# Two of four weight sums by an adding DMA, token sums in the phase ahead, and seven products from the second pair of FFN 2 to 4

**Trace summary.** The page is one execution under the profiler, slowest core; times in us unless marked ns, Lnnn a source line. Parts: engine busy times, 40 slices in busy tenths (PEclk is TensorE's granted clock), DMA queues, the critical chain, the costliest instruction groups (busy, mean ns, idle before and its releaser), DMA issues.

```text
span 2173.9 us, 40698 instructions
## 1 busy us (share of the span) xinstructions
PE 2146.8 (99%) x16360; PEld 2124.8 (98%) x16360; DVE 1521.3 (70%) x2361; ACT 942.5 (43%) x1495; POOL 46.9 (2%) x51
## 2 busy tenths in 40 slices
PE   8999999999999999999999999999999999999997
PEld 8999999999999999999999999999999999999997
DVE  6898657585555798838669984763676557988385
ACT  5435435453434344525444452544322444445253
POOL 0000000001100000000000000000021100000000
PEclk9999999999999999999999999999999999999999
DMA  5222312233332232222323222232122322223222
GB/s 189 78 88 95 109 68 87 90 104 125 106 119 81 78 98 87 89 86 90 105 68 98 87 97 97 76 99 91 56 86 95 103 90 76 88 89 105 78 87 73
DMA packets 72577, 201.57 MB, mean 93 GB/s; under 512 B 7268, under 2 KB 26980, under 8 KB 72448
## 3 DMA queue, kind: packets, MB, share of 16 engines
q1 hardware_dynamic: 72448, 199.80, 28.0%
HBM read 187.82 MB, written 11.95 MB: 92 GB/s over the span
## 4 chain that ended last, share of the span: by engine, by line
PE 95%; DVE 3%; ACT 1%; issue 1%; DMA 0%; POOL 0%; SPq 0%; DVEq 0%; POOLq 0%
PE ps L480 51%; PE ps L537 33%; PE ps L758 5%; PE ps L609 1%; PE ps L789 1%; PE ps L778 1%; DVE w_lo L1806 1%; PE ps L792 0%; PE ps L808 0%; PE ps L618 0%; PE ps L801 0%; PE ps L802 0%; PE ps L632 0%; DMA x<-in_x 0%; DVE x L2618 0%
## 5 line engine op out<-in xcount | busy, mean ns | idle before, releaser
L480 PE MATMUL ps<-h_hi,w_hi 128*128 128x288 f32 x1616 | 347.2, 292 | 0.7 <-DVE w_lo L1791 0.7
L480 PE MATMUL ps<-h_lo,w_hi 128*128 128x288 f32 x1616 | 347.5, 292 | 0.0
L537 PE MATMUL ps<-th_hi,w_hi 128*128 128x288 f32 x1088 | 320.2, 294 | 2.6 <-ACT scratch L1228 2.6
L537 PE MATMUL ps<-th_lo,w_hi 128*128 128x288 f32 x1088 | 320.9, 295 | 0.0
L537 PE MATMUL ps<-th_hi,w_lo 128*128 128x288 f32 x1088 | 319.8, 294 | 0.0
L480 PE MATMUL ps<-h_hi,w_lo 128*128 128x288 f32 x1360 | 290.2, 292 | 0.0
L480 PE MATMUL ps<-xn_hi,w_hi 128*128 128x288 f32 x1152 | 258.3, 299 | 10.1 <-DVE w_lo L1791 9.0
L1791 DVE TENSOR_TENSOR w_lo<-raw,w_hi 128x1024 fp32r<-128x1024 f32 x196 | 234.0, 1230 | 38.9 <-ACT w_hi L1194 37.3
L480 PEld LDWEIGHTS ps<-h_hi,w_hi 128*128 128x128 f32 x1616 | 259.2, 187 | 0.9 <-DVE w_lo L1791 0.9
L480 PEld LDWEIGHTS ps<-h_lo,w_hi 128*128 128x128 f32 x1616 | 259.3, 187 | 0.3
L480 PE MATMUL ps<-xn_hi,w_lo 128*128 128x288 f32 x1152 | 252.7, 294 | 0.0
(11 more groups left out here) (282 smaller groups left out, 3928.8 us busy)
## 6 DMA issues: line engine op xcount, KB each, us to landing
raw<-in_w_gate SPq DMA_DIRECT2D x88, 512.0 KB, 3.4
raw<-in_w_up SPq DMA_DIRECT2D x88, 512.0 KB, 4.0
raw<-in_w_down SPq DMA_DIRECT2D x64, 512.0 KB, 3.5
raw<-in_w_mix SPq DMA_DIRECT2D x64, 512.0 KB, 4.1
raw<-in_w_down SPq DMA_DIRECT2D x32, 384.0 KB, 3.1
state_s<-in_state_c SPq DMA_DIRECT2D x4, 1024.0 KB, 7.6
out_c_s<-state_s SPq DMA_DIRECT2D x4, 1024.0 KB, 4.6
state_s<-in_state_g SPq DMA_DIRECT2D x4, 1024.0 KB, 6.4
```

Of the source, the lines that this page charges most:

```text
L480: ins = nc.tensor.matmul(o, a, b[:, c] if c is not None else b, start=first and j == 0, stop=last and j == 2)
L537: ins = nc.tensor.matmul(ps[:, bank, FIRST], left, b_, start=first and k == 0 and j == 0, stop=k == KT_X // 2 - 1 and j == 2, skip_group_c ...
```

**Old kernel.**

| | us |
|---|---|
| median of 3 runs | 2177.97 (2176.3 to 2178.09) |
| the profiled execution | 2175.82 |
| its span, first to last instruction | 2173.9 |
| TensorE busy in it | 2146.8 |
| VectorE busy | 1521.3 |
| ScalarE busy | 942.5 |
| GpSimd busy | 46.9 |

**Reference program.**

```
for l in range(2):
    x = x + 0.5 * swiglu(rmsnorm(x, norm_w[l, 0]), w_gate[l, 0], w_up[l, 0], w_down[l, 0])
    x = x + mixer(rmsnorm(x, norm_w[l, 1]))     # layer 0 mLSTM, layer 1 gated linear attention
    x = x + 0.5 * swiglu(rmsnorm(x, norm_w[l, 2]), w_gate[l, 1], w_up[l, 1], w_down[l, 1])
out = rmsnorm(x, final_norm_w)

def swiglu(x, w_gate, w_up, w_down):            # 1024 -> 2816 -> 1024
    return (silu(x @ w_gate) * (x @ w_up)) @ w_down
```

**Modification.** It has four parts.

1. **Weight sums.** Gate and up are stored as one tensor `w_gu` in order W12, W11, W21, W22 (odd gate, even gate, even up, odd up; half a block, 512 columns, each). For each seven-product pair SyncE loads W11 a second time (`s3_start`), and GpSimd issues a DMA that adds (W21, W22) from memory onto (W11, W21) in `raw`: this gives S3 = W11 + W21 and S1 = W21 + W22 in one transfer of 128x1024. The sign of the up half is turned, which the factors -0.5 and -1.0 later on make good. VectorE is left with S2 and S4. `bc`, which mixers use, moves into a part of `raw`.
2. **Products.** Their order is now W11, S3, S2, W12, S1, W22, S4; the first product is copied by ScalarE into the bank where W12 is then accumulated, and one more sum is left to TensorE's accumulation, so that `part` is done twice and not four times. SiLU, scaling and the row product read PSUM.
3. **Token sums ahead.** For FFNs 2, 3 and 4 they are formed for each pair of `x` tiles in `x_ready`, in the D or OUT phase ahead; the sums of squares (`feed_sums`, two matmuls) stand inside pair 0. With this all pairs but the first have seven products (`PLAIN = (5, 1, 1, 1)`): 80 pairs in all, not 68. FFN 1 keeps its five plain pairs.
4. **Bank order in D phases.** The two halves of the tokens are done one after the other, and not in turn, in the second block of pair 0 (groups 0 and 1, `by_bank`) or in pair 1 (group 2, `pair_by_half`).

```diff
+PLAIN = (5, 1, 1, 1)
...
+                sp.dma_start(raw_unit(half, S3_AT),
+                             io["w_gu"][bass.ds(m, 1), :, UNIT:2 * UNIT].rearrange("o p n -> p (o n)"))\
+                    .then_inc(s3_full[half], 16)
...
+                elif consumer:
+                    iteration(0, first_norm=True, seven=(1,))
+                    with pe.Fori(1, ph["pairs"] // 2) as i:
+                        iteration(i, seven=(0, 1))
+                elif ph["kind"] == "D":
+                    iteration(0, **(dict(by_bank=(0,)) if ph["k"] == KT_X else dict(by_half=(1,))))
+                    iteration(1)
...
+                act.wait_ge(product_done, 6 * w + 1)
+                product_copy(ps[:, 4 * half, FIRST], half)
+                unit_high(half, U_S1, raw_unit(half, S1_AT)).then_inc(unit_hi, 1)
...
+            def weight_sums(ffn):
+                for ph in PHASES:
+                    if ph["kind"] != "G" or ph["ffn"] != ffn:
+                        continue
+                    for m in range(ph["skip"], ph["pairs"]):
+                        i, half, pair = m // 2, m % 2, ph["base"] + m
+                        pool.wait_ge(raw_full[2 * half + 1], 8 * (pair - half) + 16)
+                        pool.wait_ge(s3_full[half], sums_at(ph, i, half))
+                        G.dma_start(raw[:, half, S3_AT:S1_AT + UNIT], io["w_gu"][ffn * (D_FF // P) + ph["k0"] + m, :,
+                                                                                2 * UNIT:4 * UNIT],
+                                    accum_op=ALU.add).then_inc(sums_full[half], 16)
...
             def seven_pair(j, ph, i, half, before, last):
...
+                dve.wait_ge(unit_hi, 4 * w + 3)
+                unit_low(half, U_S1, raw_unit(half, S1_AT)).then_inc(unit_lo, 1)
                 if before:
                     rows_low(ph, *before)
                 dve.wait_ge(hi_done, 2 * pair + 2)
+                unit_low(half, U_W22, raw_unit(half, W22_AT)).then_inc(lo_done, 1)
+                dve.wait_ge(copy_done, 3 * w + 2)
                 dve.wait_ge(product_done, 6 * w + 2)
+                V.tensor_tensor(ps[:, b + 2, FIRST], ps[:, b + 3, FIRST], U2_COPY, ALU.add).then_inc(part_ready, 1)
+                dve.wait_ge(unit_hi, 4 * w + 4)
+                unit_low(half, U_S4, s4(half)).then_inc(unit_lo, 1)
                 if last:
                     split(PHASES[j + 1], 0, 0, (0,))
                 else:
+                    sum_2(ph, *after)
+                    sum_4(ph, *after)
+                    weights_low(ph, *after)
+                dve.wait_ge(copy_done, 3 * w + 3)
+                V.tensor_tensor(ps[:, b + 3, FIRST], ps[:, b + 3, FIRST], U4_COPY, ALU.add).then_inc(part_ready, 1)
...
             def d_phase(j, ph):
...
                     if ph["last"]:
+                        late_low(j, pp)
+                    add_to_x(ph, pp, -0.5, final=ph["last"])
+                    if ph["last"]:
+                        x_ready(j, ph, pp)
```

More of the change, by code:

```diff
@@ L32 @@
 SSQ_LAST = 4 * (N_NORMS - 1)
+PLAIN = (5, 1, 1, 1)
 def schedule():
-    out, pair, hidden, seven = [], 0, 0, 0
+    out, pair, hidden, seven, by_half = [], 0, 0, 0, [0, 0]
     for layer in range(2):
@@ L461, in _ @@
                     continue
-                with sp.Fori(1 if j == 0 else 0, ph["pairs"] // 2) as i:
-                    for s in range(4):
-                        load(ph, i, s)
+                if ph["kind"] == "G" and ph["group"] == 0:
+                    for m in range(2 if j == 0 else 0, ph["pairs"]):
+                        for blk in range(2):
+                            load(ph, m // 2, 2 * (m % 2) + blk)
+                        if m >= ph["skip"]:
+                            s3_start(ph, m // 2, m % 2)
+                    continue
+                with sp.Fori(0, ph["pairs"] // 2) as i:
+                    for half in range(2):
+                        for blk in range(2):
+                            load(ph, i, 2 * half + blk)
+                        if ph["kind"] == "G":
+                            s3_start(ph, i, half)
             for c in range(2):
@@ L1838, in sums_low @@
             def sums_low(ph, i, half):
                 w = ph["seven"] + 2 * i + half
-                dve.wait_ge(unit_hi, 5 * w + 2)
-                unit_low(half, 2, by_tile(S2)).then_inc(unit_lo, 1)
-                dve.wait_ge(unit_hi, 5 * w + 3)
-                unit_low(half, 3, by_tile(S3)).then_inc(unit_lo, 1)
-            def part(dst, half, bank, copy):
-                return V.tensor_tensor(dst, ps[:, 4 * half + bank, FIRST], copy, ALU.add).then_inc(part_ready, 1)
+                dve.wait_ge(unit_hi, 4 * w + 1)
@@ L1880, in seven_pair @@
             def seven_pair(j, ph, i, half, before, last):
-                pair, w = ph["base"] + 2 * i + half, ph["seven"] + 2 * i + half
+                pair, w, b = ph["base"] + 2 * i + half, ph["seven"] + 2 * i + half, 4 * half
                 after = step(i, half)
@@ L1955, in u_low, with feeds @@
                 dve.wait_ge(u_lo_done, n + 1)
+            def feeds(j):
+                return j + 1 < len(PHASES) and PHASES[j + 1]["kind"] == "G" and PHASES[j + 1]["skip"] == 1
             def t_sums(ph, pp):
```

401 lines of the change are left out of this document (237 added, 164 removed).

**Estimate beforehand.** TensorE, busy 2146.8 of 2173.9 us, was taken as the bound. The terms -16.95 - 4.5 + 0 + 3.2 + 1.6 + 0 = -16.6 gave 2159.2 from the profiled 2175.82, plus 2.15 to the median: 2161.4 us, range 2156 to 2173.

**Effect.** Change in run time: -0.73%.

The changed kernel takes 2161.47 us, the median of three runs (2161.43 to 2162.07), against 2177.97 before. The ratio is 0.9927, with a 95% interval of 0.9905 to 0.995: faster by 16.5 us. The forecast was 2161.4. That it is hit so closely is partly luck. The profiled execution of after took 2162.07 us (span 2160.3), that of before 2175.82, so between the two traces lie 13.7 us (13.6 between the spans) and not 16.5. My sum, made against the trace, was 16.6. Three us of it are wrong, and the better part of this document is about where they went.

The account below looks back on a forecast made before the run.

Parts of the forecast that it names:

- part 1: Pairs 1 to 4 of FFNs 2, 3 and 4 become seven-product pairs: 5.65 us less a FFN, -16.95 us.
- part 2: Opening seven-product pairs of FFNs: less VectorE work ends TensorE's wait before the third product, 1.12 us four times, -4.5 us.
- The room left to VectorE: Seven-product pairs of group 0: VectorE has 9.1 us of work in a pair of 11.10 us.
- part 3: In the 80 seven-product pairs, GpSimd's accumulating DMA lands in 6 us, hidden by VectorE's own order: 0 us.
- The budget of 10.7 us: Seven-product pairs: time from the adding DMA's issue until TensorE waits, 8.6 us to VectorE's need plus 2.1.
- rival (a): The accumulating DMA is late: each two pairs lose its excess over 10.7 us; 2213 us at 12; chance 0.10.
- part 4: Token sums moved ahead delay VectorE in FFN 2's last down phase; FFN 3's first pairs wait: +3.2 us.
- The 0.5 us for a later copy: FFN 3's opening: the same VectorE delay leaves the copy for pair 2 about 0.5 us late, +0.5 us.
- part 5: Down phases: a block done bank by bank costs 0.13 us more, 8 x 0.13 + 3 x 0.20 = +1.6 us.
- part 6: Program start: four tiny VectorE operations for the negated weights are covered by TensorE's idle time: 0 us, otherwise 0.6.

**Why the prediction was right, and where it was not.**

**Twelve pairs** (part 1, -16.95): 3 x 5.68 = 17.04 measured. Right.

**The lost stall** (part 2, -4.5): 1.10 in FFN 1, 1.11 in FFN 2, by the same rows in FFN 4. Right. That VectorE's load makes the stall is shown by the run with more work; how much of its going is owed to the lighter load and how much to the new order of the products is not. The room left to VectorE was put a full us too high.

**The adding DMA** (part 3, 0): right. It lands in 6.4 us (guess 6, ends 4 to 7.6), and no TensorE instruction of after waits behind a sum. The budget of 10.7 us is 9.7 by the trace of after and 11.0 by the run with the delay, so it was about right. Of its terms the 2.1 behind VectorE's need are 2.0; the 8.6 ahead of it are 7.6, since GpSimd issues the sum at 1.1 us before the pair and not at 2 (181.28 against 182.40). TensorE has 3 us or more to spare; VectorE, with under 1, was nearer to waiting than the sum said. The Trainium skill, "DMA: Bandwidth & Descriptors", Anatomy of one DMA, gave an estimate of 3.2 us, or 4.4 with the bytes counted twice. The trace has 6.4, and the measurement decides. With VectorE working nearly without a pause, the issue on GpSimd took 0.86 to 1.01 us, and nothing of the 5 us delay feared in rival (a) is seen.

**Sums in the phase ahead** (part 4, +3.2): 3.1 by the run with five plain pairs, in two waits at the places named. The 0.5 us for a later copy isn't there as an idle row.

**Bank order** (part 5, +1.6): the step that failed. From 6.37 against 6.24 us in the earlier trace rows I took a price for bank order. The number measured is +3.4 (8 x 0.27 and 3 x 0.40), and it is a difference of two larger ones: without bank order the changed kernel has its down phases at 133.3 ns (8 x 1.27 and 3 x 0.95, +13.0), most likely through the new order of the products ahead of them, and the block by bank takes back 8 x 1.00 and 3 x 0.55, -9.65. The 6.24 of the earlier trace rows was a block at 130 ns, the 6.37 one ahead of the switch. What the diff seemed to pay for is what saves it.

**The start** (part 6, 0): +0.5, of which 0.15 belongs to the change. Another 0.5 is in the program's last chain (52.0 us from the last down phase's start, 51.5 in before), and it isn't the change's: eight of the thirteen traces of changed kernels have 51.4. The two matmuls near the end of that chain, in after and then in the run with th_lo behind the add to x:

```profile
2151.68 1.33 PE L1225 MATMUL ps<-scratch,cst 128*128 128x288 f32 x2 [3.67 <-DVE scratch L2757]
```

```profile
2149.25 0.75 PE L1225 MATMUL ps<-scratch,cst 128*128 128x288 f32 x2 [3.67 <-DVE scratch L2756]
```

In after the granted clock there is 0.50, the level of 1.2 GHz, and in the other 1.00; TensorE had been idle for 3.67 us in both. The last 0.4 is in the two later groups of the four FFNs (88.85 for 88.80, and 66.64 for 66.60).

With these the trace's sum is -17.0 - 4.4 + 0 + 3.1 + 3.4 + 0.5 + 0.5 + 0.4 = -13.5, and 13.6 us lie between the two spans. The forecast's -16.6 was 3 us too good, or 2.5 without the slow end of after's trace. It came out at the median since I added 2.15 us for the distance of before's profiled run to its median: all other runs of before, fourteen by now, took 2176.3 to 2178.09 us, so that one, at 2175.82, was the fastest of all. After's is 0.6 above its median. The range of 2156 to 2173 would have held either.

**What to carry to other kernels.**

Where TensorE is 99% busy, one or two per cent lie in the spacing of matmuls, at a full clock and with no idle row. Look at the mean spacing of each stretch before and after an edit, ahead of it too, since what precedes a stretch can set its pace to its end. And a block's time in the trace is no price for its form: undo the form on the chip before charging it. An experiment that adds a delay needs the delay itself measured, in all its instances, before it goes into a formula; here it was 10 us and not the 6 to 9 intended.

**What the runs showed of the hardware.**

A stretch of 288-column matmuls that alternate between two banks has two stable cadences at the granted clock of 1.00: 128 and 132 ns in turn (130.0), or 140, 131, 131, 131 (133.3). Each held for up to 384 matmuls, across waits that were already fulfilled and across a loop's jump. Which one it is was decided at the entry, in all 112 down phases with k = 8: 130.0 if the last matmul ahead was the slow one of its cycle of four, 133.3 if the slow one stood one or two places further back.

An accumulating DMA of 512 KB from DRAM to SBUF landed 5.1, 6.4 and 7.9 us after issue (least, median, most of 80), where plain loads of 512 KB took 3.6 to 4.4 in the same kernel (medians of three tensors; single ones 3.0 to 10). A load of 32 KB issued by GpSimd right behind such a DMA landed after 4.8 to 5.4 us (18 loads of the run with the delay), against a median of 2.5 for the others.

The granted clock fell to 1.2 GHz for 3.4 us while TensorE counted as busy, 0.2, 0.6 and 1.3 us behind 2.2 us of matmuls of four columns each, in three of fourteen traces; in the eleven others no fall followed the same matmuls. In the last chain of after it was at that level when two matmuls ran behind 3.67 us of idle time (0.50 in the stretch, 1.33 us for the two), and in another run at the higher one (1.00, 0.75 us).
